# A two-layer hybrid decoder: the order of work in the token mixer changed on every engine

### What is the reference?

```python
def _token_mixer(x, positions, w_in, conv_w, a_log, dt_bias, gdn_g, lb, hg_g, merge_b, w_branch, w_out):
    proj = x @ w_in
    ...
    o = _head_groupnorm(_retention(q, k, _heads(r_v.astype(f32), HEAD_V)))
    y_ret = jax.nn.silu(r_g.astype(f32)) * o.reshape(b, s, V_WIDTH)
    ...
    o = _head_rms(_gated_delta(q, k, _heads(v, HEAD_V), g, beta), gdn_g)
    y_gdn = jax.nn.silu(g_z.astype(f32)) * o.reshape(b, s, V_WIDTH)
    ...
    o = _head_rms(o, hg_g)
    y_hg = jax.nn.sigmoid(h_g.astype(f32)) * o.reshape(b, s, V_WIDTH)
    branches = jnp.stack([y_ret, y_gdn, y_hg], axis=2).astype(x.dtype)
    projected = jnp.einsum('bsnv,nvd->bsnd', branches, w_branch)
    gates = jax.nn.sigmoid(m_g + merge_b).reshape(b, s, N_BRANCH, D_MODEL)
    merged = jnp.sum(gates * projected, axis=2)
    return merged @ w_out

def _head_rms(o, g):
    return o * lax.rsqrt(jnp.mean(jnp.square(o), axis=-1, keepdims=True) + NORM_EPS) * g.astype(jnp.float32)

def reference(...):
    for l in range(DEPTH):
        h = _token_mixer(...)
        x = _layer_norm(ALPHA * x + h, ln1_g[l], ln1_b[l])
        h = _moe(x, router_w, router_b, moe_w_gate[l], moe_w_up[l], moe_w_down[l])
        x = _layer_norm(ALPHA * x + h, ln2_g[l], ln2_b[l])
    return x
```

### What was edited?

- **Roots.** The reciprocal roots of the retention norm and of the two RMS norms were Ln and Exp on ScalarE; now GpSimd adds the small constant and raises to the power -0.5 (8 numbers a partition).
- **Inverse.** Level 0 starts from the identity, so its products are replaced by eight transposes; `yz0` and ScalarE's copy of `x0` are gone. The later levels move to other places between the blocks.
- **Output blocks.** The halves of blocks 30 and 31 are computed as 30 low, 31 low, 30 high, 31 high; the transposes of the second half of `merged` come after the first of them.
- **Order.** On ScalarE the logarithm for `gnorm` comes before the two exponentials of the forget gate; on VectorE the middle of block 6 holds less; the scaling of `hout` comes before the split of block 19's units; several steps move between `pre` and `post`.
- **Filler.** The `keep_busy` ahead of the expert choice goes from 20 products to 8.

```diff
+LAST_UNITS = [(NBLK - 2, 0), (NBLK - 1, 0), (NBLK - 2, 1), (NBLK - 1, 1)]
...
-         ("x0", "a", (0, 1)), ("h2", "v", (2, 3)), ("yz0", "v", ALL), ("ryt", "va", ALL), ("x1", "a", (0, 1)),
-         ("h3", "v", (2, 3)), ("yz1", "v", ALL), ("h4", "v", (2, 3)), ("x2", "a", (0, 1)), ("h5", "v", (2, 3)),
-         ("yz2", "v", ALL), ("h6", "v", (2, 3)), ("x3", "a", (0, 1)), ("h7", "a", (2,)), ("yz3", "v", ALL),
-         ("h8", "v", (2, 3)), ("hout", "va", ALL), ("x4", "a", (0, 1)), ("yz4", "v", ALL), ("x5", "a", (0, 1)),
+         ("x0", "v", (0, 1)), ("h2", "v", (2, 3)), ("x1", "a", (0, 1)), ("ryt", "va", ALL), ("yz1", "v", ALL),
+         ("h3", "v", (2, 3)), ("x2", "a", (0, 1)), ("h4", "v", (2, 3)), ("yz2", "v", ALL), ("h5", "v", (2, 3)),
+         ("x3", "a", (0, 1)), ("h6", "v", (2, 3)), ("yz3", "v", ALL), ("h7", "a", (2,)), ("x4", "a", (0, 1)),
+         ("h8", "v", (2, 3)), ("hout", "va", ALL), ("yz4", "v", ALL), ("x5", "a", (0, 1)),
...
+                    b, half = LAST_UNITS[u - MIX_UNITS + 4] if u >= MIX_UNITS - 4 else (u // 2, u % 2)
+                    sp.dma_start(raw[:, u % RAW], unit_source(BLOCKS[b], half, lay)).then_inc(raw_in[u % RAW], 16)
...
+                def root(src, i, signal):
+
+                    nc.gpsimd.tensor_tensor(rstd[:, :], src, rms_eps[:, :], ALU.add).then_inc(root_sum, 1)
+                    pool.wait_ge(root_sum, lay * 3 + i)
+                    nc.gpsimd.tensor_tensor(rstd[:, :], rstd[:, :], nhalf[:, :], ALU.pow).then_inc(signal, 1)
+
                 pool.dma_start(gain[:], bcast(hgrn_g[lay])).then_inc(gain_in, 16)
-                for i in range(3):
+                for i in range(2):
                     merge_bias(i)
+                pool.wait_ge(s["rvar"], lay + 1)
+                root(rstd[:, :], 1, s["rrstd"])
+                merge_bias(2)
...
                     if l == 0:
                         need("gkk_in")
-                    else:
-                        need("level_t", l, LEVELS)
+                        for i in range(8):
+                            last = turn(pc[:, i // 4, (i % 4) * P:(i % 4) * P + P], at[:, i, :])
+                        last.then_inc(core_done, 1)
+                        return
+                    need("level_t", l, LEVELS)
...
-                inverse_yz(0)
+                inverse_x(1)
                 project(12, xt, mid=lambda: turned("ryt", y, "y_done", 1, 3))
-                inverse_x(1)
+                inverse_yz(1)
                 both_parts("ryt")
                 project(13, yt2, mid=lambda: h_level(3))
-                inverse_yz(1)
+                inverse_x(2)
                 project(14, xt, mid=lambda: h_level(4))
-                inverse_x(2)
+                inverse_yz(2)
                 project(15, yt2, mid=lambda: h_level(5))
-                inverse_yz(2)
+                inverse_x(3)
                 project(16, xt, mid=lambda: h_level(6))
-                inverse_x(3)
+                inverse_yz(3)
                 project(17, xt, rows=False, mid=lambda: h_level(7))
-                inverse_yz(3)
+                inverse_x(4)
                 project(18, xt, mid=lambda: h_level(8))
                 attend("hout", lambda h, t: atth[:, 4 * t + h, :], lambda h: atth2[:, h, :], (11, 12))
                 project(19, xt)
-                inverse_x(4)
-                project(20, xt, rows=False, mid=lambda: inverse_yz(4))
+                inverse_yz(4)
+                project(20, xt, rows=False)
...
+                def project_out(i):
+
+                    u, (b, half) = MIX_UNITS - 4 + i, LAST_UNITS[i]
+                    pair = b % 2
+                    if half == 0:
+                        pe.wait_ge(turn_lo, lay * len(TURNS) + TURNS.index("mt") + 1)
+                        pe.wait_ge(block_read[pair], lay * (NBLK // 2) + b // 2 + 1)
+                    else:
+                        both_parts("mtb")
+                    pe.wait_ge(mix_lo, lay * MIX_UNITS + u + 1)
+                    wh, wl = whi_m[:, u % 2], wlo_m[:, u % 2]
+                    for t in range(TT):
+                        for k in range(4):
+                            kk = 4 * half + k
+                            ts_ = slice(t * P, (t + 1) * P)
+                            o = pb[:, 2 * pair + t, :]
+                            mm(o, yth[:, kk, ts_], wh[:, k, :], start=(kk == 0), stop=False)
+                            mm(o, yth[:, kk, ts_], wl[:, k, :], start=False, stop=False)
+                            last = mm(o, ytl[:, kk, ts_], wh[:, k, :], start=False, stop=(kk == KD - 1))
+                    last.then_inc(half_done if half == 0 else block_done[pair], 1)
+
                 project(29, yt2, mid=lambda: merged_half(0))
+                project_out(0)
                 merged_half(1)
-                project(30, yt2, parts="mt")
-                project(31, yt2)
+                for i in range(1, 4):
+                    project_out(i)
...
-                keep_busy(pb[:, 0, :], 20)
+                keep_busy(pb[:, 0, :], 8)
...
-                    A.do(fn(ss[:, :], ss[:, :], ACT.Ln, scale=1.0 / HV, bias=eps[:, 0:1]))
-                    A.settle()
+                    A.tell(s["squares"])
...
-                def forget_exps():
-                    A.settle()
-                    A.do(fn(hg, hg, ACT.Exp, scale=-1.0))
-                    give(fn(he, he, ACT.Exp, scale=-1.0), "hf_exp")
-                    core("gnorm")
-                    read(fn(sq[:].rearrange("p k t -> p (k t)"), pc[:].rearrange("p b n -> p (b n)"), ACT.Ln, bias=eps[:, 0:1]), "gnorm")
-
                 around(4, forget_parts)
-                around(5, mid=forget_exps)
+                core("gnorm")
+                read(fn(sq[:].rearrange("p k t -> p (k t)"), pc[:].rearrange("p b n -> p (b n)"), ACT.Ln, bias=eps[:, 0:1]), "gnorm")
+                A.settle()
+                A.do(fn(hg, hg, ACT.Exp, scale=-1.0))
+                give(fn(he, he, ACT.Exp, scale=-1.0), "hf_exp")
+                around(5)
...
-                need("rvar")
-                A.do(fn(rstd[:, :], rstd[:, :], ACT.Ln, bias=eps[:, 0:1]))
-                A.settle()
-                give(fn(rstd[:, :], rstd[:, :], ACT.Exp, scale=-0.5), "rrstd")
-                inverse_x(0)
...
-                def row_beta():
-                    core("grow")
-                    read(stt(at[:], pc[:, 2:4, :].rearrange("p b (h t) -> p (b h) t", h=H), -1.0, mcast(strict, 8), ALU.mult, ALU.mult),
-                         "grow")
-
-                    need("hf_lns")
-                    for h in range(H):
-                        V.do(stt(hk[:, h, :], hk[:, h, :], omlbl[:, h:h + 1], he[:, h, :], ALU.mult, ALU.mult))
+                need("hf_lns")
+                for h in range(H):
+                    V.do(stt(hk[:, h, :], hk[:, h, :], omlbl[:, h:h + 1], he[:, h, :], ALU.mult, ALU.mult))
+
+                def log_sums():
                     V.do(tt(hf, hg, hf, ALU.subtract))
                     V.settle()
                     for i in range(8):
                         h, t = i // 2, i % 2
                         V.do(v.tensor_tensor_scan(hg[:, h, t * P:(t + 1) * P], ones[:, :], hf[:, h, t * P:(t + 1) * P], 0.0, ALU.mult, ALU.add))
-                    h_differences(0)
-
-                around(6, mid=row_beta)
-
+
+                around(6, mid=log_sums)
+                core("grow")
+                read(stt(at[:], pc[:, 2:4, :].rearrange("p b (h t) -> p (b h) t", h=H), -1.0, mcast(strict, 8), ALU.mult, ALU.mult),
+                     "grow")
+                h_differences(0)
...
+                core("x0")
+                V.hold()
+                V.do(v.copy_predicated(ui[:], mcast(maskt[:, 0, :], 8), at[:]))
+                read(v.copy_predicated(ti[:], mcast(mask[:, 0, :], 8), pc[:, 0:2, :].rearrange("p b (h t) -> p (b h) t", h=H)), "x0")
+                V.settle()
+                V.tell(s["level_t"])
...
-                around(19, mid=lambda: rms_scale("hout", 1))
+                rms_scale("hout", 1)
+                around(19)
+                inverse_read(4)
                 gated(2, 18, 19)
-                around(20, mid=lambda: inverse_read(4), after=lambda: conv(20, 3, (0, 1)))
+                around(20, after=lambda: conv(20, 3, (0, 1)))
...
-                around(30, lambda: residual(30, 0))
+                residual(30, 0)
```

More of the change, by code:

```diff
@@ L139, in build_decoder @@
         lgk, lbk = lgkb[:, 0:KD], lgkb[:, KD:2 * KD]
-        nhalf = sb("nhalf", [P, 2])
-        room = sb("room", [P, 104])
+        nhalf, rms_eps = sb("nhalf", [P, 8]), sb("rms_eps", [P, 8])
+        room = sb("room", [P, 90])
         stats, mv = sb("stats", [P, 8, 12]), sb("mv", [P, 8, 2])
@@ L262, in build_decoder @@
         core_read = {"v": sem("core_read_v"), "a": sem("core_read_a")}
+        root_sum = sem("root_sum")
         setup_v, setup_a, setup_p = sem("setup_v"), sem("setup_a"), sem("setup_p")
@@ L268, in build_decoder @@
```

(76 more changed lines are left out.)

### What does the profiler show before the change?

One profiled execution on the slowest core, in us unless ns is written; L12 is line 12 of the kernel. 1 busy time (PEld: TensorE's weight loads), 2 busy tenths in 40 slices (PEclk: granted clock), 3 DMA queues, 4 the chain that ended last, 5 costly groups with the idle time before them and its releaser, 6 DMA issues.

```text
span 1695.0 us, 22406 instructions
## 1 busy us (share of the span) xinstructions
PE 1537.0 (91%) x8143; PEld 1320.1 (78%) x8143; DVE 1190.2 (70%) x1216; ACT 965.2 (57%) x842; POOL 38.6 (2%) x57
## 2 busy tenths in 40 slices
PE   4998999989998999998769899998999989999985
PEld 3977888888878787787569688897988787777764
DVE  4658766465657888888656677656555588898985
ACT  2664444535533877877536735445435357878873
POOL 3000000000000000000010000000000000000000
PEclk9999999999998999999979999999999989999998
DMA  7544344444425899999465343444444368999991
GB/s 230 161 138 153 116 135 135 145 134 144 143 99 212 311 349 344 349 347 358 164 193 157 122 156 112 137 141 147 131 140 146 124 234 331 350 338 354 351 353 68
DMA packets 101661, 349.71 MB, mean 206 GB/s; under 512 B 7736, under 2 KB 8416, under 8 KB 76960
## 3 DMA queue, kind: packets, MB, share of 16 engines
q1 hardware_dynamic: 98560, 339.03, 57.3%
q0 software_dynamic: 2976, 9.07, 1.9%
HBM read 347.03 MB, written 1.05 MB: 205 GB/s over the span
## 4 chain that ended last, share of the span: by engine, by line
PE 65%; DVE 16%; issue 9%; ACT 8%; SPq 0%; DMA 0%; PEldq 0%; PEld 0%; DVEq 0%; POOL 0%; ACTq 0%
PE pb L515 9%; PE pb L517 9%; PE pb L516 9%; DVE wlo L1811 7%; ACT whi L1221 3%; PE pc L805 3%; PE pb L828 3%; PE pb L524 3%; PE pb L526 3%; PE pb L527 3%; PE pc L885 2%; PE pc L817 2%; PE pc L887 2%; ACT whi_m L983 2%; PE pc L818 2%
## 5 line engine op out<-in xcount | busy, mean ns | idle before, releaser
L1400 DVE TENSOR_TENSOR wlo_m<-raw,whi_m 128x2048 fp32r<-128x2048 f32 x128 | 295.1, 2306 | 329.2 <-ACT whi_m L983 324.6
L983 ACT ACTIVATE whi_m<-raw 128x2048 fp32r<-128x2048 f32 x128 | 244.1, 1910 | 450.0 <-PE pb L517 344.0
L1811 DVE TENSOR_TENSOR wlo<-raw,whi 128x2048 fp32r<-128x2048 f32 x128 | 292.8, 2289 | 60.4 <-ACT whi L1221 60.4
L1221 ACT ACTIVATE whi<-raw 128x2048 fp32r<-128x2048 f32 x128 | 244.2, 1909 | 48.5 <-PE pc L887 30.1
L515 PE MATMUL pb<-whi_m,xth 128*128 128x512 f32 x576 | 233.2, 405 | 9.5 <-DVE wlo_m L1400 9.5
L516 PE MATMUL pb<-wlo_m,xth 128*128 128x512 f32 x576 | 226.5, 393 | 0.0
L517 PE MATMUL pb<-whi_m,xtl 128*128 128x512 f32 x576 | 226.3, 393 | 0.0
L817 PE MATMUL pc<-whi,xg 128*128 128x512 f32 x512 | 202.9, 396 | 20.8 <-DVE wlo L1811 20.8
L818 PE MATMUL pc<-wlo,xg 128*128 128x512 f32 x512 | 199.7, 390 | 0.0
L1811 DVE TENSOR_TENSOR wlo<-more,whi 128x2048 fp32r<-128x2048 f32 x64 | 143.8, 2286 | 5.9 <-ACT whi L1221 5.8
L817 PEld LDWEIGHTS pc<-whi,xg 128*128 128x128 f32 x512 | 96.1, 188 | 52.7 <-DVE wlo L1811 33.5
(11 more groups left out here) (363 smaller groups left out, 2609.8 us busy)
## 6 DMA issues: line engine op xcount, KB each, us to landing
raw<-in_w_in SPq DMA_DIRECT2D x96, 1024.0 KB, 5.7
raw<-in_moe_w_gate SPq DMA_DIRECT2D x64, 1024.0 KB, 6.7
raw<-in_moe_w_up SPq DMA_DIRECT2D x64, 1024.0 KB, 5.4
more<-in_moe_w_down SPq DMA_DIRECT2D x64, 1024.0 KB, 6.8
raw<-in_w_branch SPq DMA_DIRECT2D x24, 1024.0 KB, 5.1
raw<-in_w_out SPq DMA_DIRECT2D x8, 1024.0 KB, 5.0
mbias<-in_merge_b POOLq DMA_DIRECT2D x12, 256.0 KB, 4.0
x<-in_x SPq DMA_DIRECT2D x1, 1024.0 KB, 5.8
```

The costliest lines, as they stand in the source:

```text
L983: A.do(fn(whi_m[:, u % 2], raw[:, u % RAW], ACT.Copy), mix_hi, lay * MIX_UNITS + u + 1)
L1221: A.do(fn(whi[:, c % SPLIT], ring(c), ACT.Copy), split_hi, base + c + 1)
L1400: V.do(tt(wlo_m[:, u % 2], raw[:, u % RAW], whi_m[:, u % 2].bitcast(F32), ALU.subtract), mix_lo, lay * MIX_UNITS + u + 1)
L1811: V.do(tt(wlo[:, c % SPLIT], ring(c), whi[:, c % SPLIT].bitcast(F32), ALU.subtract), split_lo, base + c + 1 + RING)
```

### What were the times without the change?

| | |
|---|---|
| time, median of 3 | 1697.78 us (1696.69 to 1699.16) |
| profiled execution: its time / its span | 1696.74 / 1695.0 us |
| TensorE busy | 1537.0 us (91%), 8143 matmuls |
| VectorE busy | 1190.2 us (70%) |
| ScalarE busy | 965.2 us (57%) |
| GpSimd busy | 38.6 us (2%) |
| granted TensorE clock, mean | 0.968 |
| chain that ended last | TensorE 65%, VectorE 16%, issue 9%, ScalarE 8% |
| second layer, 854 to 1366 us (its mixer stage) | TensorE busy 477.71 of 512.00 us |

### What was expected?

TensorE was taken to set the mixer stage's pace, mostly with unchanged weight products. Waits 34, spared products 9, slow records 7 and filler 5 us sum to 55 us; less a fifth, 44 us, giving 1654 us, range 1640 to 1672.

### Faster or slower?

New time over old: 0.9657, so faster.

| | before | after |
|---|---|---|
| time, median | 1698.47 us (1696.69 to 1699.83) | 1640.33 us (1638.40 to 1641.29) |
| ratio, with its 95% interval | | 0.9657 (0.9640 to 0.9674) |
| span of the profiled execution | 1695.0 us | 1636.5 us |
| TensorE busy | 1537.0 us, 8143 matmuls | 1509.0 us, 8015 matmuls |
| VectorE, ScalarE, GpSimd busy | 1190.2, 965.2, 38.6 us | 1190.1, 945.8, 52.4 us |

The kernel is 58 us faster. TensorE has 128 matmul records less and 28 us less busy time, so about half of the gain is waiting.

The account below looks back on a forecast made before the run.

Parts of the forecast that it names:

- The waits: Mixer stage, both layers: TensorE's waits for `hout` scaling, `gnorm` logarithm, block 6's middle and last merge mostly vanish, 34 us.
- Why `hout` came late: Inverse's chain, fourth step: scaling stood behind two tiny ScalarE functions and a split; GpSimd root and new order gain 15.0 us.
- The clock behind a wait: Slow TensorE records after the waits for `hout` and `gnorm` run at full speed: about 1.8 us each, four times, 7 us.
- the prediction's early terms: Early mixer: `gnorm` logarithm 6.3 us, block 6's shorter middle 7.5 us, full-speed records after the `gnorm` wait.
- Level 0 without products: Inverse's level 0: 32 records fewer (3.6 us), the rest become cheaper transposes (0.9 us): 4.5 us a layer, 9 us in all.
- The filler: Ahead of the expert choice: with 16 records instead of 40 the wait ends with the choice, 2.4 us a layer, 5 us.
- The discount: Whole sum: a fifth off 55 us, for tighter splits on ScalarE and VectorE and smaller waits left behind, giving 44 us.
- The rival: Inverse's new places, longer GpSimd chain or lower experts' clock open waits over 22 us a layer: about 1703 us; slower given 0.03.

### Why was the prediction right in its time, and wrong in several of its steps?

**Main cause.** The gain of 58 us is the new order of the small steps and weight splits on ScalarE and VectorE, which took away waits of TensorE and the low clock behind them. With the order of blocks 2 to 8 alone put back into the changed kernel, it took 1667.26 instead of 1640.33 us: 27 us. With the order around the scaling of `hout` and the roots both put back, it took 1659.31 us: 19 us. Added up, that is 46 of the 58 us; the two were not put back together. Of the 46 us, 32 are waits by the traces (17.5 and 14.8 us). That the rest is the low clock behind them is an estimate from the granted clock and not a separate run: over 60 us of the first layer's early stretch it was 0.91 with the old order and 1.00 with the new.

**The waits: right.** The prediction took four waits of TensorE (15.0, 6.3, 9.5 and 5.2 us over both layers) as nearly all gained, 34 us. In the trace after, three are gone and the fourth is 1.2 us. It put the small waits beside them at nothing: one behind VectorE's step for `atth` fell from 2.4 to 0.5 us, and a second one for split weights, 2.1 us, is gone.

**Why `hout` came late: the gain right, the cause half wrong.** The prediction said that the scaling of `hout` came late because it stood behind two small ScalarE functions and a split, and named the root on GpSimd and the new order together as the cure. In the trace before, the root was ready 8.7 us before the scaling began: what it waited for was the split, which itself had to wait for ScalarE until 338.1 us. With the new order and the roots back on ScalarE the kernel took 1640.54 us, no change. With the roots on GpSimd and the old order it took 1649.29 us, with a wait of 3.1 us a layer; with both old, 1659.31 us and 7.4 us. The order alone does it, and it gained 18.8 us with the roots on ScalarE. The GpSimd root is worth 10 us only where the scaling stands behind the split. The Trainium skill, page "ScalarE: Activation LUTs", section "What ACT_TABLE_LOAD costs", gives about 1283 ns for a table load and 1380 ns more for a drain at each switch. The trace agrees with the load (1.28 us), but two switches with their two small functions took 3.1 us in all, so no such drain shows here and the measurement decides.

**The clock behind a wait: right in kind, too small.** The prediction gave 7 us to matmuls that follow the waits for `hout` and `gnorm` at half clock, and none to the other waits. In the kernel before, the granted clock also averaged 0.87 from 111 to 150 us of the first layer, where VectorE's long middle of block 6 held back a split, and 0.93 from 491 to 517 us, around the output blocks; after the change it is 1.00 from 42 to 487 us. So the early order was worth 27 us where the prediction's early terms sum to 6.3 + 7.5 + 3.6 = 17.4 us: by the traces 3.7 us more of waits, and for the rest the clock. The stretch from the transposes of `gyt` to those behind the norm gained 4.4 us in the first layer, where the clock had been down, and 2.8 us in the second, where it had been 1.00 (1300 to 1359 us); 5.2 us were predicted for both. The two levels are 1.2 and 2.4 GHz: sixteen records of the inverse took 3.50 us at the lower and 1.79 us at the higher one before. The Trainium skill, page "TensorE: Matmul & The Clock Gate", section "HAM oscillation — how this bites in real kernels", says that a wait can throttle TensorE's clock so that the next work starts slow; by that rule, the traces agree, with the wait for `y` (7.5 us idle, then 3.50 us) as the plainest case.

**Level 0 without products: wrong.** The prediction credited 9 us of spared TensorE work in full. Alone in the kernel before, this part gave 1700.00 against 1697.91 us: TensorE waited 3.7 us a layer for VectorE to read the banks, and the sixteen transposes behind the wait ran at a granted clock of 0.57. In the changed kernel VectorE reads them earlier, but 2.7 us a layer of a new wait for the retention's `ytl` stand at that place. Between the retention's scores and the scores times values for `hout` the lead grows by 0.2 us in the first layer and falls by 1.3 us in the second; with the 1.8 us of later work that the changed kernel does there, some 2.0 and 0.5 us of the 9 us are left (an estimate from the timelines). Spared work there is only worth as much as the other engines' steps let TensorE run ahead.

**The filler: wrong.** The prediction gave 2.4 us a layer for fewer filler products ahead of the expert choice, read from the first layer and doubled (the two times that it names, 539.8 and 537.0 us, lie 2.8 us apart; 2.5 us came there). Counted from the transposes behind the norm, TensorE takes up the choice after 15.4 us instead of 17.8 us in the first layer, but in the second after 15.4 instead of 16.2 us. There the router's products had run faster before (4.22 us against 5.99 us), so the filler ended sooner and left less to gain. Even this does not last: the granted clock is 0.50 from 507 to 517 us, and of the lead of 32.6 us at the choice 30.2 us are left when the second layer begins, where 30.1 us had been reached ahead of the filler. In the second layer the lead goes from 58.2 us at those transposes to 59.0 us at the choice and back to 58.3 us at the first gather. So about 0.1 us a layer is left. That the lower clock comes from the shorter filler was not tried alone.

**The discount: wrong, and partly luck.** The prediction summed 55 us and took a fifth off for new waits, which gave 44 us. New waits exist (5.4 us for `ytl`, 5.7 us for the choice, where filler had run before), yet 58 us came out. By the runs and traces the spared products and the filler, 14 us of the sum, gave some 3 us. The early order gave 10 us more than its terms, the output blocks 2 us more, and the stretch with the second RMS norm 2 us that nobody had counted. So some terms were 11 us too high and others 14 us too low, and it is luck that their sum before the discount came close. The measured 1640.33 us lies 0.33 us inside the range of 1640 to 1672 us.

**The rival: did not happen as a whole.** It feared new waits of more than 22 us a layer from the inverse's new places, from the two dependent GpSimd steps, or from a lower clock at the start of the experts. The GpSimd steps took 0.20 and 1.66 us, and the scaling ended at 320.3 us where TensorE needed the banks at 322.5 us. The other two came in small: a wait of 2.7 us a layer for `ytl`, and the granted clock of 0.50 behind the choice, which went with the loss of the filler's gain.

Some 12 us are not pinned by an experiment. By the traces, 7.2 us are the stretch with the interleaved output blocks and 2.1 us the stretch from the transposes of `hyt` to those of `gyt`, which also holds the second RMS norm; the rest includes what level 0 keeps.

### What carries over to other kernels?

Where a busy TensorE is fed by hand-ordered splits, look at what stands ahead of each split and of each read that frees a bank: moving one step past a split was worth more here (18.8 us) than making the function ahead of it fast on another engine (10 us in the old order, nothing in the new) or sparing products (nothing alone). Count with each removed wait the matmuls behind it that ran at the lower clock. Read each term in every layer: the filler, level 0 and the output blocks gave less here in the second than in the first. A saving in TensorE's work counts only if the next step that TensorE meets is already free; follow the banks and the readers to there before crediting it.

### What did the runs show of the hardware that had not been expected?

- Taking 32 matmul records and half of 16 others out of each layer of the kernel before left the time at 1.0015 (1.0004 to 1.0026) of before.
- Two small functions of 8 numbers a partition with their table loads took 3.1 us on ScalarE; add and power on GpSimd took 0.20 and 1.66 us. In the new order the difference was not to be seen: 1640.54 against 1640.33 us.
- A wait of 2.7 us for `ytl` left the granted clock at 1.00 in the first layer (204 to 218 us). In the second layer the same wait, also 2.7 us, was followed by slow records: the first six products of the level behind it started 0.4 us apart or more instead of 0.22 us.
